# A weight stream laid out in 32 regions of HBM instead of 128

## The chip, the cores and the metric

The kernel runs on the 8 cores of one Trainium2 chip. Each core executes the same program on arrays of its own. The metric is the device time of the slowest core in microseconds (us). All data is 32-bit floating point.

## What is computed

The reference is one decoder layer over 256 positions and 2048 channels. Three sub-layers follow one another, each ending in a LayerNorm of `ALPHA * x + sublayer(x)`:

```python
proj = x @ w_in
y_nsa = nsa_attention(...) @ w_branch_nsa          # compressed, selected and sliding-window attention
y_mla = mla_attention(...) @ w_branch_mla          # low-rank keys and values, rotary key
mg = jax.nn.sigmoid(proj[..., OFF_MERGE:]).reshape(B, T, N_BRANCHES, D)
mix = (mg[:, :, 0] * y_nsa + mg[:, :, 1] * y_mla) @ w_mix_out
x = layer_norm(ALPHA * x + mix)
x = layer_norm(ALPHA * x + memory_attention(x, mem, ...))    # 4 heads, 256 memory tokens
x = layer_norm(ALPHA * x + peer_ffn(x, ...))                 # top 16 of 128 x 128 experts, 8 heads
```

Each core computes 32 of the 256 tokens. The weights of all products have to pass through each core once, and the rows of the chosen experts (tables `peer_u` and `peer_v`) are gathered for each token.

## The kernel before

**The stream.** All dense weights of the layer are cut into units of 128 partitions x 2048 numbers (8 KiB for a partition, 1 MiB in all). `weight_stream` puts the 185 units (`WEIGHT_UNITS`) side by side, in the order in which TensorE uses them, into one array `stream` of 128 rows. Row p holds what partition p gets of every unit, so a row is 185 x 8 KiB = 1480 KiB long, and the same columns of two neighbouring partitions lie 1480 KiB apart in HBM. Every core has its own copy of the array.

**The transfers.** SyncE (SP) issues the transfers in the order of the units (L469 to L476). A planner, `slots_of_units`, gives each a place among 18 slots of SBUF (`t_ring`, `t_ring_flat`, `t_ring_mid`), and joins 2 or 4 neighbouring units into one transfer where neighbouring slots are free: `WIDTH` says how many. There are 77 transfers, 13 of one unit, 42 of two and 22 of four. A partition's piece of one transfer is therefore 8, 16 or 32 KiB without a gap. Before a transfer, `wait_slot_free` lets SP wait until TensorE has used what lay in the slot.

**The order of the work.** TensorE waits in `landed` for the transfer that holds its next unit. In the first quarter the units are used by matmuls over all 256 tokens (`turned_unit`, L570, and `plain_unit`, L583), woven with quick units over the core's own 32 tokens (`quick_unit`, L535). Later nearly all are quick units. After the last unit (mix and memory projections, then the query of the expert layer), GpSimd (POOL) issues indirect DMAs (L1360) that gather 16 KiB of `peer_uv` for each partition, a row of `peer_u` and one of `peer_v`, the last few 8 KiB at a time; VectorE takes the dot products (L1303), and TensorE sums the rows of `peer_v` (L872).

**What else moves.** `x_all` and `mem_t` are 2 MiB each and come in on SP's queue too; small constants come in at the start.

Of the kernel before, what the change touches and what calls it, by code (L numbers as in the profile page):

```python
# [26 lines left out]
P = 128  # L27
# [26 lines left out]
UNIT = 2048  # L54
# [44 lines left out]
WEIGHT_UNITS = len(STREAM)  # L99
# [46 lines left out]
def slots_of_units():  # L146

    freed = {k: k - SLOTS for k in range(SLOTS)}
    slots, before, width = [], [], {}
    events = {start for start, _, _ in CLOSED}  # L150
    u = 0
    while u < UNITS_ALL:
        for start, group, until in CLOSED:
            for k in group if u == start else ():
                if until is None:
                    del freed[k]
                else:
                    freed[k] = until
        slot = min(freed, key=freed.get)
        taken = (slot,)  # L160
        for group in TOUCHING:
            n = len(group)
            patience = n if n == 2 else 7
            if (len(taken) == 1 and slot in group and 2 <= u and u + n <= WEIGHT_UNITS and not events & set(range(u + 1, u + n))
                    and (n == 2 or QUADS_FROM <= u < QUADS_TO)
                    and all(k in freed and freed[k] <= max(freed[slot] + patience, -1) for k in group)):
                taken = group
        if u in HELD and len(HELD[u][0]) == 2:
            taken = min((group for group in TOUCHING if len(group) == 2 and all(k in freed for k in group)),
                        key=lambda group: max(freed[k] for k in group))  # L170
        width[u] = len(taken)
        for k in taken:
            slots.append(k)
            before.append(max(freed[j] for j in taken))
        for k in taken:
            freed[k] = u
            u += 1
    return slots, before, width


SLOT, FREE_AFTER, WIDTH = slots_of_units()
# [60 lines left out]
def layer_kernel(nc, a, out):  # L242
    ctx = ExitStack()
    with ctx:
# [12 lines left out]
        def sem(name):  # L257
            return ctx.enter_context(nc.semaphore(name))

        (ring,), (_, x_all, mem_t, x_own, q_t, qn_t, o_nsa, o_mla, merge_nsa, bias) = overlay(  # L260
            "ring", (RING + 6) * UNIT, [("ring", [P, RING + 6, UNIT], F32)],
            [("ring_only", [P, RING, UNIT], F32), ("x_all", [P, KD, T], F32), ("mem_t", [P, KD, T], F32)]
# [94 lines left out]
        unit_in = [sem(f"unit_in{k}") for k in range(SLOTS)]  # L357
# [63 lines left out]
        def place(unit):  # L421

            return slots[SLOT[unit]]

        def place_of_all(unit):

            n = WIDTH[unit]
            return place(unit) if n == 1 else ring[:, SLOT[unit]:SLOT[unit] + n, :].rearrange("p k c -> p (k c)")

        def wait_slot_free(eng, unit):  # L430

            last = FREE_AFTER[unit]
            if last < 0:
                return
            if last < WEIGHT_UNITS:
                eng.wait_ge(used, last + 1)
            elif HELD[last][0] == "u":
                eng.wait_ge(dotted, HELD[last][1] + 1)
            else:
                eng.wait_ge(used, WEIGHT_UNITS + HELD[last][1] + 1)  # L440
# [21 lines left out]
        @block.sync  # L462
        def _(sp):

            sp.dma_start(x_all[:, :, :], a["x_all"]).then_inc(x_in, 16)
            sp.dma_start(x_own[:, :, :], a["x_own"]).then_inc(own_in, 16)
            for u in range(WEIGHT_UNITS):
                if u == MEM_FROM:

                    sp.wait_ge(used, max(n for n in range(u) if SLOT[n] in SLOT_MEM) + 1)  # L470
                    sp.dma_start(mem_t[:, :, :], a["mem_t"]).then_inc(mem_in, 16)
                if u in WIDTH:
                    wait_slot_free(sp, u)
                if u not in WIDTH:
                    continue
                sp.dma_start(place_of_all(u), a["stream"][:, u * UNIT:(u + WIDTH[u]) * UNIT]).then_inc(unit_in[SLOT[u]], 16)  # L476
                if u == 0:
                    for dst, src in const_loads:
                        sp.dma_start(dst, src).then_inc(const_in, 16)
            sp.wait_ge(normed, 1)  # L480
            sp.dma_start(out, res3[:, :]).then_inc(stored, 16)
            sp.wait_ge(stored, 16)
# [530 lines left out]
        def _(dve):  # L1013
# [222 lines left out]
            def sixteen(lists):  # L1236

                for v, _, s in lists:
                    ins = dve.max(v[:, 0:8], s)
                chain.link(ins)  # L1240
                for v, at, s in lists:
                    ins = dve.max_index(at[:, 0:8], v[:, 0:8], s)
                chain.link(ins)
                for v, _, s in lists:
                    ins = dve.match_replace(s, v[:, 0:8], s, -3e38)
                chain.link(ins)
                for v, _, s in lists:
                    ins = dve.max(v[:, 8:16], s)
                chain.link(ins)
                for v, at, s in lists:  # L1250
                    ins = dve.max_index(at[:, 8:16], v[:, 8:16], s)
                chain.link(ins)
# [116 lines left out]
def units_of(w, slices):  # L1369

    k, n = w.shape
    return w.reshape(k // (slices * P), slices, P, n).transpose(0, 2, 1, 3).reshape(-1, P, UNIT)


def weight_stream(i):
    w_in = i["w_in"][0]
    off_kv, off_gate = D, D + 6 * 2 * HD
    off_mla_q = off_gate + 3 * HEADS
    off_mla_kv = off_mla_q + HEADS * (NOPE + ROPE)
    off_merge = off_mla_kv + KV_RANK + ROPE  # L1380
    mla_q = w_in[:, off_mla_q:off_mla_kv].reshape(D, HEADS, NOPE + ROPE)
    kv = [w_in[:, off_kv + 256 * k:off_kv + 256 * (k + 1)] for k in range(6)]
    gate_cols = w_in[:, off_gate:off_mla_q].reshape(D, 3, STEPS, GRP).transpose(0, 3, 2, 1).reshape(D, 3 * HEADS)
    small = np.concatenate([w_in[:, off_mla_kv + KV_RANK:off_merge], gate_cols,
                            np.zeros((D, P - ROPE - 3 * HEADS), np.float32)], 1)
    parts = {"small": units_of(small, KD), "cmp": units_of(np.concatenate([kv[0], kv[1]], 1), 4),
             "ks": units_of(np.concatenate([kv[2], kv[4]], 1), 4), "vs": units_of(np.concatenate([kv[3], kv[5]], 1), 4),
             "w1k": units_of(i["cmp_k_w1"][0], 8), "w1v": units_of(i["cmp_v_w1"][0], 8),
             "ckv": units_of(w_in[:, off_mla_kv:off_mla_kv + KV_RANK], 4),
             "r0": units_of(mla_q[:, :, NOPE:NOPE + HALF].reshape(D, -1), 4),  # L1390
             "r1": units_of(mla_q[:, :, NOPE + HALF:].reshape(D, -1), 4),
             "mk": units_of(i["mem_w_k"][0], 4), "mv": units_of(i["mem_w_v"][0], 4), "mq": units_of(i["mem_w_q"][0], 4)}
    columns = {"q": w_in[:, 0:D], "n": mla_q[:, :, 0:NOPE].reshape(D, -1), "a": w_in[:, off_merge:off_merge + D],
               "b": w_in[:, off_merge + D:off_merge + 2 * D], "nb": i["w_branch_nsa"][0], "mb": i["w_branch_mla"][0],
               "mix": i["w_mix_out"][0], "mo": i["mem_w_o"][0], "pq": i["peer_w_query"][0]}
    for name, w in columns.items():
        for c in range(4):
            parts[f"{name}{c}"] = units_of(w[:, 512 * c:512 * (c + 1)], 4)
    uk = i["mla_w_uk"][0].reshape(KV_RANK, STEPS, GRP, NOPE).transpose(1, 3, 2, 0).reshape(STEPS, 1, P, UNIT)
    uv = i["mla_w_uv"][0].reshape(4, P, STEPS, 512).transpose(2, 1, 0, 3).reshape(STEPS, 1, P, UNIT)  # L1400
    for s in range(STEPS):
        parts[f"uk{s}"], parts[f"uv{s}"] = uk[s], uv[s]
    units = np.stack([parts[n][m] for n, m in STREAM])
    return units.transpose(1, 0, 2).reshape(P, -1)


def shared_arrays(i):
# [40 lines left out]
```

## Time and profile before

| | |
|---|---|
| median of 3 runs | 801.05 us (798.64 to 802.38) |
| the profiled execution | 802.91 us |
| its span, slowest core (core 0) | 800.5 us |
| spans of the 8 cores | 794.7 to 800.5 us |
| moved by DMA on core 0 | 267.63 MB, mean 334 GB/s |
| TensorE busy (matmul) | 523.0 us, 65% of the span |
| VectorE, ScalarE, GpSimd busy | 26%, 8%, 6% of the span |

The span runs from the first to the last instruction of a core; the execution's own time is 2.4 us longer. The share of the DMA engines is the mean over the 16 engines of a core: at 1.00 each has a packet in flight all the time. It says that they are occupied, not that they run at their best rate.

### The profile page before, as it was taken

The numbers are of one execution on the slowest core, as the hardware profiler recorded it, in microseconds if no ns is written. First come the engines' busy times: TensorE is split into PE (matmuls) and PEld (weight loads), VectorE is DVE, ScalarE is ACT, GpSimd is POOL, SyncE is SP. The second block draws the span as 40 slices with busy tenths as digits, with TensorE's granted clock in tenths as the row PEclk, the third lists the DMA queues.
The fourth block names the chain that finished last, engine by engine and source line by source line (L and its number), as shares of the span: only waits on it lengthen the run. The fifth ranks groups of instructions, "written<-read, shape, count | busy, mean of one in ns | idle before, by whom it ended". The sixth has DMA issues, their size and how long they took to land.

```text
span 800.5 us, 7378 instructions; the slowest of 8 cores (794.7 to 800.5 us)
## 1 busy us (share of the span) xinstructions
PE 523.0 (65%) x3160; PEld 235.2 (29%) x3160; DVE 209.4 (26%) x499; ACT 62.5 (8%) x166; POOL 51.2 (6%) x50
## 2 busy tenths in 40 slices
PE   1999999789786776579949545477754443322333
PEld 1876753343242322236613101123321000000000
DVE  0101000221221111010010110143595953344445
ACT  0000000210320010010000000001112000000001
POOL 1010000001000000000000000000030441111200
PEclk9999999889998787788988867699887555555555
DMA  8999999999899999999999999999999999999993
GB/s 268 345 337 336 342 334 342 350 342 339 288 315 341 339 345 351 344 343 345 343 348 342 346 350 338 345 345 346 342 340 350 343 346 341 347 339 350 343 342 142
DMA packets 18287, 267.63 MB, mean 334 GB/s; under 512 B 2742, under 2 KB 3227, under 8 KB 3792
## 3 DMA queue, kind: packets, MB, share of 16 engines
q1 hardware_dynamic: 12384, 199.15, 72.2%
q0 software_dynamic: 5296, 67.84, 24.6%
q8 instruction: 25, 0.41, 0.2%
q10 hardware_dynamic: 576, 0.18, 0.1%
q14 instruction: 6, 0.05, 0.0%
HBM read 266.88 MB, written 0.28 MB: 334 GB/s over the span
## 4 chain that ended last, share of the span: by engine, by line
DMA 56%; PE 38%; DVE 3%; ACT 2%; issue 1%; POOL 0%; SPq 0%; POOLq 0%; DVEq 0%; ACTq 0%
DMA t_ring<-stream 35%; DMA t_ring<-peer_uv,t_experts 16%; PE big L570 11%; PE acc L535 9%; PE big L583 9%; DMA t_ring<-peer_uv,t_last_rows 5%; PE big L708 2%; PE big L872 1%; PE acc L557 1%; DVE t_ring L1303 1%; PE big L631 1%; PE fold L524 1%; PE att L602 1%; ACT t_probs L908 1%; PE att L654 0%
## 5 line engine op out<-in xcount | busy, mean ns | idle before, releaser
L872 PE MATMUL big<-t_ring,t_diag 128*32 128x512 f32 x256 | 61.6, 1056 | 117.5 <-DVE t_diag L1309 99.3
L535 PE MATMUL acc<-t_ring,t_x_own 128*32 128x512 f32 x528 | 79.1, 694 | 38.0 <-DMA t_ring<-stream 38.0
L1303 DVE CUSTOM_DVE_ANT_0 t_ring<-t_ring,t_x_rep 128x2048 f32<-128x2048 f32 x32 | 73.3, 2291 | 71.7 <-DMA t_ring<-peer_uv,t_experts 71.0
L1030 DVE STREAM_TRANSPOSE t_partial<-acc 128x512 f32<-128x512 f32 (+1 forms) x37 | 25.9, 699 | 197.7 <-PE acc L535 177.1
L1360 POOL DMA_INDIRECT t_ring<-peer_uv,t_experts x30 | 37.4, 1248 | 513.2 <-DVE t_experts L1280 395.5
L570 PE MATMUL big<-t_x_all,t_ring 128*128 128x256 f32 x256 | 60.1, 395 | 0.0
L872 PEld LDWEIGHTS big<-t_ring,t_diag 128*32 128x32 f32 x256 | 6.5, 140 | 172.0 <-DVE t_diag L1309 149.6
L570 PEld LDWEIGHTS big<-t_x_all,t_ring 128*128 128x128 f32 x256 | 49.9, 198 | 11.5 <-issue 4.5
L583 PE MATMUL big<-t_ring,t_x_all 128*128 128x512 f32 x112 | 49.9, 599 | 0.0
L535 PE MATMUL acc<-t_ring,t_y_sum 128*32 128x512 f32 x128 | 21.7, 815 | 21.2 <-DMA t_ring<-stream 20.3
L535 PEld LDWEIGHTS acc<-t_ring,t_x_own 128*32 128x32 f32 x528 | 13.7, 117 | 63.8 <-issue 37.3
L535 PE MATMUL acc<-t_ring,t_x_t 128*32 128x512 f32 x160 | 23.6, 725 | 13.2 <-DMA t_ring<-stream 11.2
L583 PE MATMUL big<-t_ring,t_mem_t 128*128 128x512 f32 x64 | 31.0, 636 | 0.3 <-DMA t_ring<-stream 0.3
L570 PE MATMUL big<-t_mem_t,t_ring 128*128 128x256 f32 x128 | 30.1, 395 | 0.0
L535 PE MATMUL acc<-t_ring,t_o_mla 128*32 128x512 f32 x128 | 18.3, 711 | 17.9 <-DMA t_ring<-stream 17.9
L583 PEld LDWEIGHTS big<-t_ring,t_x_all 128*128 128x128 f32 x112 | 20.7, 190 | 29.3 <-issue 29.3
L570 PEld LDWEIGHTS big<-t_mem_t,t_ring 128*128 128x128 f32 x128 | 25.2, 200 | 6.1 <-issue 1.7
L535 PE MATMUL acc<-t_ring,t_o_nsa 128*32 128x512 f32 x128 | 18.0, 686 | 11.9 <-DMA t_ring<-stream 11.9
L708 PE MATMUL big<-t_ring,t_x_all 128*128 128x64 f32 x64 | 13.9, 422 | 17.0 <-DMA t_ring<-stream 17.0
L524 PE MATMUL fold<-t_partial,t_fold_m 128*32 128x128 f32 (+1 forms) x296 | 17.3, 308 | 3.8 <-DVE t_partial L1030 3.8
L1008 ACT ACTIVATE t_gelu<-t_dots 128x1 f32<-128x1 f32 x32 | 6.5, 203 | 162.8 <-DVE t_dots L1303 162.8
L524 PEld LDWEIGHTS fold<-t_partial,t_fold_m 128*32 128x32 f32 x296 | 8.8, 121 | 34.7 <-DVE t_partial L1030 17.9
(245 smaller groups left out, 426.7 us busy)
## 6 DMA issues: line engine op xcount, KB each, us to landing
t_ring<-stream SPq DMA_DIRECT2D x22, 4096.0 KB, 30.4
t_ring<-stream SPq DMA_DIRECT2D x42, 2048.0 KB, 28.2
t_ring<-stream SPq DMA_DIRECT2D x5, 1024.0 KB, 25.9
t_ring_mid<-stream SPq DMA_DIRECT2D x4, 1024.0 KB, 26.9
t_ring_flat<-stream SPq DMA_DIRECT2D x4, 1024.0 KB, 29.5
t_x_all<-x_all SPq DMA_DIRECT2D x1, 2048.0 KB, 9.7
t_mem_t<-mem_t SPq DMA_DIRECT2D x1, 2048.0 KB, 19.2
t_bias<-bias_rows POOLq DMA_DIRECT2D x4, 128.0 KB, 11.2
```

The costliest lines, as they stand in the source:

```text
L524: mm = pe.matmul(dst[i * TOK:(i + 1) * TOK, 0:blocks * TOK], fold_m[:, :], turned[:, :, i, :], start=True, stop=True)
L535: mm = pe.matmul(acc[lit(name) % 2][j * TOK:(j + 1) * TOK, :], tokens[:, GRP * m + j, :], w[:, j * 512:(j + 1) * 512], start=m == 0, stop= ...
L557: mm = pe.matmul(acc[lit(name) % 2][j * TOK:(j + 1) * TOK, 0:CMP_HID], flat[:, kv, pos, :], w[:, i * CMP_HID:(i + 1) * CMP_HID], start=pos ...
L570: mm = pe.matmul(big[b // 2][:, b % 2 * T:(b % 2 + 1) * T], w[:, j * 512 + b * P:j * 512 + (b + 1) * P], x[:, k, :], start=k == 0 and b % ...
L583: mm = pe.matmul(big[t][:, :], x[:, k, t * P:(t + 1) * P], w[:, j * 512:(j + 1) * 512], start=k == 0, stop=k == KD - 1)
L602: mm = pe.transpose(dst[:, b * P:(b + 1) * P], src[:, b * P:(b + 1) * P], ident[:, :])
L631: pe.matmul(big[1][:, 0:P], v, probs_t[:, (2 * b + t) * P:(2 * b + t + 1) * P], start=b == 0 and t == 0, stop=False)
L708: mm = pe.matmul(big[0][:, t * ROPE:(t + 1) * ROPE], x_all[:, k, t * P:(t + 1) * P], w[:, k * P:k * P + ROPE], start=k == 0, stop=k == KD - 1)
L872: mm = pe.matmul(big[1][q * TOK:(q + 1) * TOK, :], diag[:, pair % 2, j, :], rows[:, q * 512:(q + 1) * 512], start=pair + j == 0, stop=pair ...
L1030: dve.transpose(partial[:, n % 2, 0:cols], acc[n % 2][:, 0:cols]).then_inc(acc_taken[n % 2], 1)
L1303: dve.tensor_tensor_reduce(rows, rows, x2_rep[:, :], 1.0, 0.0, ALU.mult, ALU.add, dots[:, pair, j:j + 1]).then_inc(dotted, 1)
L1360: pool.indirect_dma_start(to, None, table, bass.IndirectOffsetOnAxis(ap=index, axis=0)).then_inc(rows_in[SLOT[unit]], 16)
```

## The change

The array `stream` becomes one of 32 rows ("regions"), each for four neighbouring partitions. Within a region the data of one transfer is together: the piece of the first partition, behind it that of the second, third and fourth, then the next transfer. So the four pieces of a transfer of 1, 2 or 4 units form one run of 32, 64 or 128 KiB, and regions are 4 x 1480 = 5920 KiB apart. The bytes, the transfers, their order, their waits and where they land in SBUF are the same; what each of the 128 partitions gets is the same. The source of each transfer is now written with three dimensions (32 regions, 4 partitions, columns), the destination still with two (128 partitions, columns). The host arranges the array before the launch.

```diff
@@ -473,7 +473,8 @@
                     wait_slot_free(sp, u)
                 if u not in WIDTH:
                     continue
-                sp.dma_start(place_of_all(u), a["stream"][:, u * UNIT:(u + WIDTH[u]) * UNIT]).then_inc(unit_in[SLOT[u]], 16)
+                rows = a["stream"][:, 4 * u * UNIT:4 * (u + WIDTH[u]) * UNIT].rearrange("g (i c) -> g i c", i=4)
+                sp.dma_start(place_of_all(u), rows).then_inc(unit_in[SLOT[u]], 16)
                 if u == 0:
                     for dst, src in const_loads:
                         sp.dma_start(dst, src).then_inc(const_in, 16)
@@ -1401,7 +1402,9 @@
     for s in range(STEPS):
         parts[f"uk{s}"], parts[f"uv{s}"] = uk[s], uv[s]
     units = np.stack([parts[n][m] for n, m in STREAM])
-    return units.transpose(1, 0, 2).reshape(P, -1)
+    rows = units.transpose(1, 0, 2).reshape(P // 4, 4, WEIGHT_UNITS, UNIT)
+    runs = [rows[:, :, u:u + WIDTH[u]].reshape(P // 4, -1) for u in WIDTH if u < WEIGHT_UNITS]
+    return np.concatenate(runs, 1)
```

## Rows read from the trace of the kernel before

**Rows 1.** The page: DMA share and rate in 40 slices of 20 us, and totals.

```profile
DMA  8999999999899999999999999999999999999993
GB/s 268 345 337 336 342 334 342 350 342 339 288 315 341 339 345 351 344 343 345 343 348 342 346 350 338 345 345 346 342 340 350 343 346 341 347 339 350 343 342 142
```

**Rows 2.** The page: queues of core 0 (packets, MB, share of 16 engines' span).

```profile
q1 hardware_dynamic: 12384, 199.15, 72.2%
q0 software_dynamic: 5296, 67.84, 24.6%
```

**Rows 3.** The page: the chain that ended last, by engine.

```profile
DMA 56%; PE 38%; DVE 3%; ACT 2%; issue 1%; POOL 0%; SPq 0%; POOLq 0%; DVEq 0%; ACTq 0%
```

**Rows 4.** Windows of core 0: us, busy times, granted clock, DMA share, GB/s.

```profile
20.00:200.00 180.00, 173.28 (x957) 103.62 (x960) 20.42 (x65) 12.71 (x35) 5.65 (x10) 0.97 0.99 341
...
300.00:380.00 80.00, 57.35 (x347) 29.41 (x344) 7.72 (x22) 5.42 (x15) 0.00 (x0) 0.79 1.00 347
500.00:580.00 80.00, 54.59 (x430) 22.13 (x426) 30.22 (x80) 7.12 (x14) 0.00 (x0) 0.86 0.99 345
660.00:780.00 120.00, 38.69 (x160) 4.04 (x160) 50.04 (x59) 3.95 (x20) 18.09 (x17) 0.50 0.99 344
```

**Rows 5.** Longer windows of core 0, same columns.

```profile
240.00:460.00 220.00, 157.75 (x975) 71.28 (x976) 23.43 (x58) 13.32 (x33) 0.00 (x0) 0.83 0.99 344
460.00:600.00 140.00, 85.90 (x678) 31.72 (x670) 52.35 (x165) 10.97 (x23) 6.67 (x7) 0.81 0.99 344
```

**Rows 6.** Window 300:380 on core 7, the highest of the eight cores, same columns.

```profile
300.00:380.00 80.00, 56.38 (x358) 29.17 (x351) 7.79 (x19) 5.09 (x15) 0.00 (x0) 0.83 1.01 350
```

**Rows 7.** Windows 200:220 and 220:240 of core 0, then 200:220 of core 1.

```profile
200.00:220.00 20.00, 15.02 (x87) 5.75 (x79) 5.14 (x21) 6.40 (x15) 0.00 (x0) 0.98 0.80 285
220.00:240.00 20.00, 17.46 (x136) 9.18 (x129) 5.59 (x20) 4.16 (x13) 0.00 (x0) 0.93 0.99 314
...
200.00:220.00 20.00, 15.02 (x77) 5.85 (x77) 5.14 (x21) 6.41 (x15) 0.00 (x0) 0.94 0.91 336
```

**Rows 8.** Window 200:220 of core 6, then of core 7.

```profile
200.00:220.00 20.00, 15.02 (x91) 5.86 (x82) 4.86 (x20) 6.08 (x15) 0.00 (x0) 1.00 0.80 280
...
200.00:220.00 20.00, 15.02 (x87) 6.38 (x85) 5.14 (x21) 6.68 (x16) 0.00 (x0) 0.91 0.97 367
```

**Rows 9.** DMA of window 220:800, core 0: packets and MB of the two queues.

```profile
DMA packets 11145, 195.22 MB, mean 337 GB/s; under 512 B 1248, under 2 KB 1248, under 8 KB 1376
...
q1 hardware_dynamic: 6228, 127.80, 63.8%
```

**Rows 10.** Issues of the stream by SP: duration ns min/median/max, and to landing.

```profile
L476 SPq DMA_DIRECT2D t_ring<-stream x69: 327/328/2598, 1.7 to 555.4; - x69
...
DMA to landing us min/median/max: 15.3/28.3/49.4
```

**Rows 11.** Issues of small constants by SP (L479), duration ns.

```profile
L479 SPq DMA_DIRECT2D t_ident<-c_ident x1: 820/820/820, 2.8 to 2.8; - x1
...
L479 SPq DMA_DIRECT2D t_pe_t<-pe_t x1: 451/451/451, 4.3 to 4.3; - x1
```

**Rows 12.** What SP waited for: us in total, times, longest us.

```profile
SPq L476 <- PE acc L535: 326.2, 47, 18.7
```

**Rows 13.** The chain in order of time: start us, us, what.

```profile
1.66 15.33 DMA t_ring<-stream
17.03 13.92 PE big L708 x64
```

## The prediction

> **What bounds the kernel now.** I read the page first: the slices of DMA share and rate, the queues, and the chain. The reader is to see that the DMA engines are occupied from the first slice to the last but one, that the rate stays between 334 and 351 GB/s with one gap at slices 10 and 11 [rows 1], and that over half of the chain is waiting for DMA [rows 3]. Two queues carry nearly everything: the stream's, 199.15 MB, and that of the gathers, 67.84 MB [rows 2].
>
> Next I asked what sets the rate. The windows by stage answer it, since the row length that HBM is read in differs between stages. From 20 to 200 us the stream comes in transfers of one and two units (pieces of 8 and 16 KiB): 341 GB/s. From 300 to 380 all are of four units (32 KiB): 347. From 500 to 580 all are of two units (16 KiB): 345. From 660 to 780 there is no stream, only gathered rows of 16 KiB from places that the data chooses: 344 [rows 4]. Over longer windows the 2 and 1 GB/s between the last three go away: 344 for 240 to 460, mostly four units, and 344 for 460 to 600, all two units [rows 5]. The totals say the same: the share of the 16 engines' span that a queue takes, by its bytes, is 72.2/199.15 = 0.363% per MB for the stream and 24.6/67.84 = 0.363% for the gathers [rows 2]. A stream from 128 long rows and a gather from scattered places cost an engine the same time per byte.
>
> Then, is this rate an engine's own best? No. At 200 to 220 us some cores pause because their ring is full: core 6 moves 280 GB/s and core 7 at the same time 367; core 0 moves 285 and core 1 336 [rows 7, 8]. What one core leaves, its neighbour takes: 280 + 367 = 647 for the pair. Both at once have about 2 x 344 = 688. So the two of a pair share something that ends near 690 GB/s, and one core's engines can go to at least 367. The bound is behind the engines, on the side of HBM.
>
> Last, where does time saved on DMA reach the end? Not before 200 us. From 20 to 200 TensorE is busy 173.28 of 180 us at a granted clock of 0.97 (of 2.4 GHz) [rows 4], so it sets the pace there, and the ring fills: at 200 to 220 core 0 uses 0.80 of its DMA time, that is, 0.20 x 20 = 4.0 us idle [rows 7]. Faster DMA before 200 would only make this pause longer. After 220 the DMA share is 0.99 and the engines wait for DMA. There core 0 still moves 195.22 MB, of which 127.80 MB are the queue of the stream [rows 9]; the remainder, gathers, isn't touched by the change.
>
> **The change part by part.** The sum is made against the profiled execution, 802.9 us (span 800.5 and 2.4 around it); the median is 801.05, 1.9 us less, and I give the forecast on the scale of the median.
>
> *Issue.* 77 transfers before, 77 after. The source gets a third dimension. An issue takes 328 ns in the median [rows 10]; those of small arrays at L479 took 451 to 820 ns in the same first microseconds [rows 11]. Lower bound 0. Upper bound the step from 328 to 820, 0.49 us per issue. I take 0, as bytes and rows stay, and the cover is large: SP waits 326.2 us for L535 alone [rows 12], and a transfer lands 28.3 us after its issue in the median [rows 10], behind others already queued. Only the first one is on the chain (1.66 to 17.0 us) [rows 13]; there the upper bound is 0.5 us. Were the cover gone, 77 x 0.49 = 38 us would show; it is not gone, as the engines hold some 28 us of queued work.
>
> *Descriptors.* Either each partition's piece stays one packet (8, 16, 32 KiB), or the reads are joined to longer ones, as the source now allows. Lower and upper bound come from the same rows: pieces of 16 KiB and of 32 KiB run at 345 and 347, over the longer windows at 344 both [rows 4, 5]. 0 us, at most the gain below.
>
> *Places in HBM.* This is the real content. A run without a gap becomes four times as long; the distance of 1480 KiB between a partition's piece and the next, which an engine bridges 128/16 = 8 times in a transfer, is bridged a quarter as often. What could it bring? From 16 to 32 KiB a doubling brought 0 (long windows) to 2 GB/s (short ones) [rows 4, 5], and gathers without any order cost nothing against it. So 32, 64 and 128 KiB should bring nothing. I take 344 GB/s as before: 0 us. Best bound: the stream after 220 runs at 350, the highest 80 us window of any core [rows 6]: 127.80/0.344 = 371.5 us against 127.80/0.350 = 365.1, a gain of 6.4 us. Worst bound: it runs at 334, the lowest slice without a pause [rows 1]: 127.80/0.334 = 382.6, a loss of 11.1 us; before 200 the loss of 180 x (341/334 - 1) = 3.8 us is covered by the 4.0 us of pause. On the whole -6.4 to +11.1 us.
>
> The Trainium skill has a sentence on this side (HBM Reference, Specifications): a pair of cores shares one HBM domain, about 358 GB/s for each when both stream. By that figure an estimate for the stream after 220 would be 127.80/0.358 = 357 us, 14.5 us less than now; the trace agrees on the sharing, and its best long window is 350.
>
> Sum: 0 (issue) + 0 (descriptors) + 0 (places) = no change: 802.9 on the scale of this execution, 801 on that of the median.
>
> **The rivals.**
>
> *A, no change (0.54).* As worked out. 799 to 803.
>
> *B, faster through longer runs (0.26).* For it: 20 to 200 us with the shortest pieces has the lowest rate, 341 against 344 to 347 [rows 4], and after 220 there is a slice of 315 (314 in the window 220 to 240) [rows 1, 7]; if these come from hopping between distant rows, they rise. Against it: the gathers hop most and run at 344. The part before 200 is hidden, so what counts is 127.80 MB: at 347 it is 368.3 us, 3.2 less (798); at 350 6.4 less (795). If besides the 30 GB/s missing in 220 to 240 come back, 20 x 30/344 = 1.7 us more: 793. It shows as faster from 4.0 us on, which needs a rate of 127.80/(371.5 - 4.0) = 348. The rule of the Trainium skill that fits is in DMA: Bandwidth & Descriptors, Latency and other measured facts: lock-stepped streams at row pitches of large powers of two lose rate, and tiles laid out contiguously don't. Neither 1480 nor 5920 KiB is a power of two, and no run here shows such a loss; by it B would be a small gain at best.
>
> *C, slower through places that meet (0.15).* All pieces of four units now begin on a multiple of 32 KiB (5920 = 185 x 32), those of two on 16 KiB; before, a partition's rows were shifted by 8 KiB against the next (1480 = 46 x 32 + 8), which spread the 16 engines of two cores over more positions as soon as they were out of step. If equal offsets make reads meet in one part of HBM, the rate falls after 220, where nothing covers it. Against it: gathered rows begin on multiples of 16 KiB and run at 344. Price: 340 GB/s is +4.4 us, the point from which it shows; 334 is +11.1 (812).
>
> *D, slower through another split over the engines (0.05).* If a source of 32 rows and a destination of 128 are shared out to the 16 engines differently from 128 and 128, engines may get in each other's way on the side of SBUF. The trace doesn't show such a transfer at this size. Best case nothing; worst, if engines block one another in twos: a core has shown 367 GB/s [rows 8], half is 184, and 199.15 MB take 1082 us instead of 579, some 500 us more. I put the little chance that it has at any price over +11 us. The Trainium skill (DMA: Bandwidth & Descriptors, Why a DMA increments its semaphore by 16 and not by 1) says that as many engines, up to 16, are used as divide the slowest dimension of both sides; 32 and 128 both give 16. By this rule no engine falls out.
>
> **How the numbers follow.** A measurement of this kernel tells a change from none at about 0.5%, 4 us: 797 to 805. A gives "same" nearly always (0.50 of its 0.54, the remainder to either side). B lies below 797 with 0.15 and within the band with 0.11; C above it with 0.12 and within with 0.03; D above. Faster 0.15 + 0.02 = 0.17, same 0.50 + 0.11 + 0.03 = 0.64, slower 0.12 + 0.05 + 0.02 = 0.19. That is more certain than one execution allows, since a rate 1.1% off is enough to leave the band and the slices differ by 5%: I move 0.10 out of the band, 0.07 of it to faster, as a longer run is the one thing that the change surely makes. Faster 0.24, same 0.54, slower 0.22. The range takes in B to 793 and its uncertainty of 2 us, and C to 812: 791 to 812, leaving out D and the ends of B and C. A alone would be 797 to 805.
>
> **What would show each step.** Right: windows 240:460, 460:600 and 660:780 stay at 343 to 346 GB/s, the pause at 200 to 220 stays some 4 us on core 0, issues take 0.3 to 0.5 us, q1 keeps 72% of the span. B: 240:460 and 460:600 at 348 or more while 660:780 stays at 344, and a longer pause at 200. C: the same windows at 340 or less, and no pause at 200. D: a stream far under 334 with DMA share at 1.00. What would prove me wrong is a rate of the stream that differs from that of the gathers, which the execution before doesn't show.

## The result, and the profile after

The change is slightly slower: a median of 803.81 us against 799.74 us of the kernel before, 8 runs each. Two of the 8 with the change took 834 us; the other six have a median of 803.1 us, 3.4 us more than before, ratio 1.0042 (1.0028 to 1.0056). The forecast was 801 us and no change. A repetition gave 1.0052 (1.0034 to 1.0070), one on a third chip 1.0061 (1.0038 to 1.0085).

The two profiled executions hide it. The one after took 802.46 us, the one before 802.91 us, which is the longest of its 8 runs. So one trace against one trace can't show this difference; the page of after has nearly the slices of [rows 1] and the queues of [rows 2]:

```profile
GB/s 270 345 330 338 347 329 337 344 343 343 277 319 347 348 336 351 347 346 347 345 345 351 340 350 339 343 342 340 347 349 340 340 347 351 342 346 351 350 337 147
DMA packets 18287, 267.63 MB, mean 335 GB/s; under 512 B 2742, under 2 KB 3227, under 8 KB 3792
...
q1 hardware_dynamic: 12384, 199.15, 72.3%
q0 software_dynamic: 5296, 67.84, 24.5%
```

The windows of after don't show it either. These are core 0, to be read against [rows 5] and the first row of [rows 7]:

```profile
240.00:460.00 220.00, 153.38 (x975) 69.45 (x977) 23.42 (x58) 13.32 (x33) 0.00 (x0) 0.84 1.00 346
460.00:600.00 140.00, 83.26 (x670) 30.21 (x662) 54.27 (x170) 10.97 (x23) 6.67 (x7) 0.82 0.99 343
200.00:220.00 20.00, 15.02 (x76) 5.67 (x75) 5.14 (x21) 6.40 (x15) 0.00 (x0) 0.95 0.87 304
```

By the signs that the prediction names, this execution reads as "right": 346 and 343 GB/s, and a pause of 0.13 x 20 = 2.6 us. That the stream lost rate is read below, from traces of another chip on which both layouts were traced side by side.

The packets are as many as in [rows 2]: each partition's piece stays one packet of 8, 16 or 32 KiB, although the source would now allow longer reads. What did change is the issue. These are the stream's issues by SP after (duration ns min/median/max), to be read against [rows 10], and the chain at the start against [rows 13]:

```profile
L477 SPq DMA_DIRECT2D t_ring<-stream x69: 534/535/2982, 1.7 to 557.9; - x69
```

```profile
1.67 15.66 DMA t_ring<-stream
17.33 0.04 issue
17.38 13.92 PE big L709 x64
```

An issue went from 328 to 535 ns, 207 ns more, inside the bounds of 0 and 492 ns that the prediction set. The first landing, the only one with no cover, came 0.3 us later.

**The measure that the experiments need.** Ratios are of the slowest core. In some executions two or more cores run some 25 us longer than the others at a lower clock, whatever the kernel, which left several comparisons without a usable ratio. Therefore each comparison below also has a number for pairs: of each execution the mean span of the two cores of a pair, only where neither is over 1.2% above the lowest pair of that kernel; averages by pair, this kernel minus the one before, with a 95% interval. It compares like with like within one chip. For the change it is +4.4 +- 0.5 us (30 pairs against 114) and +4.1 +- 0.6 us. Where a limit of 1.0% or 1.5% instead of 1.2% moves a small number by more than 0.3 us, the text says so.

### The profile page after: what moved, and what is told of

Same layout as the page of the kernel before. It is cut to its first block, busy times and chain, and to the rows that moved or that the text cites. A ratio compares the mean times of both kernels' runs of the same rounds, so it can differ in the third digit from the quotient of the medians.

```text
span 799.9 us, 7378 instructions; the slowest of 8 cores (795.6 to 799.9 us)
## 1 busy us (share of the span) xinstructions
PE 534.1 (67%) x3160; PEld 239.9 (30%) x3160; DVE 209.8 (26%) x499; ACT 62.5 (8%) x166; POOL 52.8 (7%) x50
## 4 chain that ended last, share of the span: by engine, by line
DMA 52%; PE 41%; DVE 3%; ACT 2%; issue 1%; POOL 0%; SPq 0%; POOLq 0%; DVEq 0%; ACTq 0%
DMA t_ring<-stream 31%; DMA t_ring<-peer_uv,t_experts 16%; PE big L571 11%; PE big L584 11%; PE acc L536 10%; DMA t_ring<-peer_uv,t_last_rows 5%; PE big L709 2%; PE big L873 1%; PE acc L558 1%; DVE t_ring L1304 1%; PE big L632 1%; PE fold L525 1%; PE att L603 1%; ACT t_probs L909 1%; PE att L655 0%
## 5 line engine op out<-in xcount | busy, mean ns | idle before, releaser
L1361 POOL DMA_INDIRECT t_ring<-peer_uv,t_experts x30 | 39.0, 1299 | 509.4 <-DVE t_experts L1281 399.0
L536 PE MATMUL acc<-t_ring,t_y_sum 128*32 128x512 f32 x128 | 24.1, 899 | 19.0 <-DMA t_ring<-stream 18.1
L584 PE MATMUL big<-t_ring,t_mem_t 128*128 128x512 f32 x64 | 34.8, 700 | 0.3 <-DMA t_ring<-stream 0.3
L536 PE MATMUL acc<-t_ring,t_o_mla 128*32 128x512 f32 x128 | 20.8, 796 | 15.7 <-DMA t_ring<-stream 15.7
L536 PE MATMUL acc<-t_ring,t_x_t 128*32 128x512 f32 x160 | 25.2, 782 | 5.8 <-DMA t_ring<-stream 3.9
L584 PEld LDWEIGHTS big<-t_ring,t_mem_t 128*128 128x128 f32 x64 | 13.5, 221 | 19.1 <-issue 17.5
```

Of the source, the lines that this page charges most:

```text
L536: mm = pe.matmul(acc[lit(name) % 2][j * TOK:(j + 1) * TOK, :], tokens[:, GRP * m + j, :], w[:, j * 512:(j + 1) * 512], start=m == 0, stop= ...
L584: mm = pe.matmul(big[t][:, :], x[:, k, t * P:(t + 1) * P], w[:, j * 512:(j + 1) * 512], start=k == 0, stop=k == KD - 1)
L1361: pool.indirect_dma_start(to, None, table, bass.IndirectOffsetOnAxis(ap=index, axis=0)).then_inc(rows_in[SLOT[unit]], 16)
```

## The experiments

**The change once more.**

> The changed kernel once more, beside the kernel before. Before this run it measured 1.0042 (1.0028 to 1.0056) against the kernel before, and each issue of the stream took 535 ns instead of 328. Theory I (issue: the third dimension of the source costs 207 ns per transfer, and a part of it isn't covered) and theory P (places: four pieces in one run make HBM slower) both expect 1.003 to 1.006 again. Theory N (no effect, the first measurement was drift of the chips) expects 0.998 to 1.002.

Ratio 1.0052 (1.0034 to 1.0070), pairs +4.4 +- 0.5 us, and +4.2, +4.5, +4.0, +4.9 us in the four pairs one by one. It isn't drift (theory N falls).

**The old places with a source of three dimensions.** The edit:

```diff
-sp.dma_start(place_of_all(u), a["stream"][:, u * UNIT:(u + WIDTH[u]) * UNIT])
+rows = a["stream"].rearrange("(g i) c -> g i c", i=4)[:, :, u * UNIT:(u + WIDTH[u]) * UNIT]
+sp.dma_start(place_of_all(u), rows)
```

> The old array of 128 rows with the same addresses as before, but each transfer's source written with three dimensions, as the change writes it. Theory I: issues take 535 ns and the time is 1.003 to 1.006 of before, all of the change's loss. Theory P: issues take 535 ns too, but the time is 1.000 (0.998 to 1.002), since addresses decide.

1.0003 (0.9989 to 1.0018), but an issue took 328 ns: rows at one equal distance are folded back to 128. So it tested nothing of the issue and became a second copy of the kernel before (pairs +0.3 +- 0.4 us). It is of use as such: same chip, same job as the changed kernel above. Here are both on core 0, windows as in [rows 4, 5]. First the copy of the kernel before:

```profile
20.00:200.00 180.00, 173.29 (x957) 102.41 (x957) 20.41 (x65) 12.72 (x35) 5.65 (x10) 0.97 1.00 337
240.00:460.00 220.00, 151.36 (x965) 68.18 (x968) 23.44 (x58) 13.33 (x33) 0.00 (x0) 0.84 1.00 341
460.00:600.00 140.00, 85.47 (x678) 31.80 (x670) 51.88 (x162) 10.98 (x23) 6.68 (x7) 0.83 1.00 337
660.00:780.00 120.00, 36.98 (x156) 4.02 (x160) 52.33 (x60) 4.05 (x20) 18.18 (x17) 0.50 0.99 342
```

And the changed kernel:

```profile
20.00:200.00 180.00, 173.29 (x968) 103.81 (x968) 20.41 (x65) 12.70 (x35) 5.66 (x10) 0.98 1.00 334
240.00:460.00 220.00, 148.22 (x956) 67.22 (x948) 23.05 (x58) 13.32 (x33) 0.00 (x0) 0.84 0.99 338
460.00:600.00 140.00, 88.47 (x666) 32.70 (x666) 44.51 (x130) 10.97 (x23) 5.73 (x6) 0.76 1.00 338
660.00:780.00 120.00, 37.27 (x156) 4.03 (x160) 51.78 (x60) 4.05 (x20) 19.28 (x18) 0.50 1.00 341
```

The last number of a row is the rate. Gathers (660 to 780) run at 342 and 341, the same. The stream loses 3 GB/s from 20 to 200 and 3 from 240 to 460, at a DMA share of 0.99 or 1.00: the engines are as occupied, and each byte takes longer. From 460 to 600 this core shows 337 and 338, where the other three that I read show 341, 341, 339 before and 338, 338, 337 after. Over cores 0, 2, 4 and 6, the window 240 to 460 has 340.5 on average before and 337.5 after. With the prediction's own sum, 127.80 MB at these rates take 375.3 and 378.7 us (an estimate): 3.4 us of the 4.4. The remainder can come from the part before 200, where the rate falls from 337.5 to 333.8 (four cores), which is 180 x (337.5/333.8 - 1) = 2.0 us, and where the pause of this chip is short. These are rows 180:200 and 200:220 of core 2, first of the copy of before, then of the changed kernel:

```profile
180.00:200.00 20.00, 20.00 (x97) 7.61 (x96) 3.40 (x9) 0.55 (x2) 2.70 (x5) 1.00 1.03 345
200.00:220.00 20.00, 15.02 (x79) 5.62 (x75) 5.14 (x21) 6.40 (x15) 0.00 (x0) 0.97 0.93 313
```

```profile
180.00:200.00 20.00, 20.00 (x89) 7.53 (x82) 3.40 (x9) 0.56 (x2) 2.70 (x5) 1.00 1.02 334
200.00:220.00 20.00, 15.37 (x75) 5.72 (x73) 5.14 (x21) 6.40 (x15) 0.00 (x0) 0.86 1.02 348
```

The pause of 0.07 x 20 = 1.4 us is gone with the changed kernel, and TensorE's busy time in the window is 15.37 instead of 15.02 us at a lower clock: the cover that the prediction counted on, 4.0 us on one core of another chip [rows 7], is smaller here.

**Whole transfers in one block.**

```diff
+rows = a["stream"][0:1, P * u * UNIT:P * (u + WIDTH[u]) * UNIT].rearrange("o (p c) -> (o p) c", p=P)
+runs = [rows[:, u:u + WIDTH[u]].reshape(1, -1) for u in WIDTH if u < WEIGHT_UNITS]
```

> The places alone, and further than the change: each transfer is one run of 1, 2 or 4 MiB in HBM, and its source has two dimensions again (128 pieces of 8, 16 or 32 KiB, one behind the other). Theory I: issues 328 ns and a time of 0.998 to 1.002 of before. Theory P: slower, at least as much as the change, 1.004 or more, as even more pieces stand together. If longer runs help (the rival of the prediction), 0.99 to 0.996.

Issues took 328 ns, the time was 1.0037 (1.0022 to 1.0051), pairs +3.0 +- 0.4 us. A layout with the cheap issue also loses: places alone are enough. The rival of a gain through longer runs falls too: here a run is 1 to 4 MiB, and it is slower.

**Regions 8 KiB longer.**

```diff
-    return np.concatenate(runs, 1)
+    return np.concatenate(runs + [np.zeros((P // 4, UNIT), np.float32)], 1)
```

> The changed kernel with each of the 32 regions 8 KiB longer (5928 KiB apart instead of 5920), so that pieces of 16 and 32 KiB no longer all begin on multiples of their own length. Issue is as in the change, 535 ns. If equal offsets are what costs (rival C of the prediction), the time comes back to 0.999 to 1.001 of before. Theory I: no different from the change, 1.003 to 1.006.

1.0024 (1.0010 to 1.0038), pairs +1.7 +- 0.4 us (+1.7, +1.8, +1.7, +1.9). It lies between both expectations: 8 KiB of padding per region, with nothing else changed, take back 2.7 of 4.4 us. So most of the loss hangs on where the regions begin, and 1.7 us stay. The rate says the same. This is core 0 on the same chip:

```profile
240.00:460.00 220.00, 150.85 (x960) 68.23 (x958) 23.42 (x58) 13.32 (x33) 0.00 (x0) 0.82 1.00 341
460.00:600.00 140.00, 90.73 (x682) 32.83 (x682) 48.11 (x147) 10.97 (x23) 5.74 (x6) 0.78 1.00 339
```

Over cores 0, 2, 4 and 6 the window 240 to 460 is back at 340.5 GB/s, as before the change, and 460 to 600 has 338.8, between the changed kernel (337.8) and the copy of the kernel before (339.5). The distance of 5928 KiB differs from 5920 in more than one way: pieces no longer all begin on multiples of 16 or 32 KiB, and no two regions share their offset within 512 KiB any more. This run doesn't tell which of the two counts.

**The issue alone, done properly.** Every four old rows are followed by 8 KiB of padding.

```diff
+rows = a["stream"][:, 0:4 * WEIGHT_UNITS * UNIT].rearrange("g (i c) -> g i c", i=4)
+sp.dma_start(place_of_all(u), rows[:, :, u * UNIT:(u + WIDTH[u]) * UNIT])
```

> The run of the old places with a source in three dimensions, done again so that the third dimension stays: in the first try it was folded away and an issue took 328 ns, which made that run a second copy of the kernel before (1.0003). Now every four rows are followed by 8 KiB of padding, so that the 128 rows can't be one dimension; within four rows the distance is the old 1480 KiB. Theory I (issue): issues 535 ns and 1.003 to 1.005 of before. Theory P (places): issues 535 ns and 0.998 to 1.002.

Its issues:

```profile
L477 SPq DMA_DIRECT2D t_ring<-stream x69: 534/535/2932, 1.7 to 569.7; - x69
```

0.9998 (0.9987 to 1.0009), pairs +0.4 +- 0.6 us. The 207 ns per issue cost nothing that shows; theory I falls. Two cautions hold for this run and the next three. The pairs of this chip spread over more than 1.2% in ordinary executions (804 to 816 us), so the limit cuts into them: with 1.0% instead, this run's number is +1.1, with 1.5% it is -0.2. And on this chip TensorE is granted less clock early. Page of this run:

```profile
PEclk9988888889989887778887867688795555555555
DMA  8999999999399999999999999999999999999994
GB/s 263 347 336 338 345 323 335 343 334 309 109 313 346 337 345 352 346 348 342 347 346 340 347 345 343 339 343 343 346 345 343 342 352 346 339 342 348 347 344 146
```

The clock is at 8 tenths from 40 to 180 us, and slice 10 falls to 109 GB/s where [rows 1] have 288. On this core (core 1) the DMA share is 0.52 from 200 to 220 and 0.79 from 220 to 240, a pause of (0.48 + 0.21) x 20 = 13.8 us. So on this chip what a layout loses before 200 us should be covered, and only the loss behind it can show; for the change that would be 3.4 us by the sum above. The change itself was not timed on this chip.

**Old rows 1504 KiB apart.**

```diff
-    return units.transpose(1, 0, 2).reshape(P, -1)
+    rows = units.transpose(1, 0, 2).reshape(P, -1)
+    return np.concatenate([rows, np.zeros((P, 3 * UNIT), np.float32)], 1)
```

> The kernel before with three units of padding at the end of each of the 128 rows: rows 1504 KiB apart (47 x 32) instead of 1480. Source in two dimensions, 328 ns. Now all pieces of one transfer begin at the same offset within 32 KiB, as in the change, but each piece stands alone. Theory P1 (equal offsets cost): 1.003 to 1.005. Theory P2 (it is that pieces stand one behind the other): 0.998 to 1.002.

1.0010 (0.9998 to 1.0022), pairs +0.4 +- 0.7 us (0.0 with a limit of 1.5%, +0.7 with 1.0%): equal offsets within 32 KiB alone cost nothing that shows. This layout says something on 512 KiB too. The 128 pieces of one transfer lie here at 16 offsets within 512 KiB, 8 pieces at each (16 x 1504 = 47 x 512). In the change the pieces of a transfer of four units do exactly the same; in the kernel before they lie at 64 offsets, 2 at each. So the set of offsets that the large transfers of the change have costs nothing that shows when the pieces stand apart.

**One block, neighbours apart.**

```diff
+rows = a["stream"][0:1, P * u * UNIT:P * (u + WIDTH[u]) * UNIT].rearrange("o (i g c) -> (o g) i c", i=4, g=P // 4)
```

> As the run with whole transfers in one block of 1, 2 or 4 MiB, but within the block the four pieces of neighbouring partitions stand 32 pieces apart, and piece 1 of all 32 groups comes first, then piece 2 and so on. Theory P2a (one engine reading on and on through a run costs): back to 0.998 to 1.002. Theory P2b (all sixteen engines reading in one block of HBM costs, whatever the order): 1.003 to 1.005, as whole transfers had 1.0037.

Inconclusive: the ratio is 1.0055 (1.0022 to 1.0087), the pairs give +0.7 +- 0.9 us (+1.1 to +1.2 with the other limits). The slowest cores were later, the typical pair was not.

**Transfers of four units alone.** They come from an array of their own:

```diff
+if WIDTH[u] == 4:
+    rows = a["quads"][:, n:n + 16 * UNIT].rearrange("g (i c) -> g i c", i=4)
+else:
+    rows = a["stream"][:, n:n + WIDTH[u] * UNIT]
```

> The change for the 22 transfers of four units alone (an array of 32 regions for them), the 55 others from an array of 128 rows as before (776 KiB apart). If runs of 128 KiB cost and shorter ones don't, 1.003 to 1.005 and the loss stands in 240 to 460 us. If it is the smaller pieces that lose, 0.999 to 1.001 and the window from 20 to 200 keeps the rate of before. If both lose alike, about 1.002.

1.0040 (1.0024 to 1.0056) from 4 runs; pairs +0.1 +- 0.8 us, or +1.1 +- 1.3 with a limit of 1.5%: again the two measures part. The edit also does more than it says. The 32 regions of the new array are 22 x 128 = 2816 KiB apart, which is 5.5 x 512, so the 128 pieces of a transfer lie at 8 offsets within 512 KiB, 16 at each, where the change has 16 offsets with 8 at each. So the run neither isolates the change for these transfers nor settles how much of the loss they carry.

**Transfers of one and two units alone**, in two comparisons on different chips (the edit is the mirror of the last).

> The other half of the run with quads alone (1.0040): the 55 transfers of one and two units come from an array of 32 regions, the 22 of four units from 128 rows (712 KiB apart). If the whole loss belongs to the transfers of four units, 0.998 to 1.001. If pieces of every length lose, 1.002 or more.

> The change for the transfers of one and two units alone, done again, as the first comparison was disturbed and gave no ratio. Whole loss with the transfers of four units: 0.998 to 1.001. Pieces of every length lose: 1.002 or more.

No ratio in either; pairs +1.7 +- 0.7 and +1.4 +- 0.7 us. It is tempting to put these 1.5 us down to the small transfers. The traces don't let me: from 240 to 460 us, where 15 of the 19 transfers issued are of four units and so still come from rows, the eight cores of the first comparison run at 338 to 340 GB/s, while the regions of two on the same chip (next run) have 340 to 342 on the four cores whose pairs count (0, 1, 4 and 5). Those rows now lie 712 KiB apart instead of 1480, and that may cost something of its own. How the loss splits between small and large transfers stays open.

**Regions of two partitions**, in two comparisons.

```diff
-a["stream"][:, 4 * u * UNIT:4 * (u + WIDTH[u]) * UNIT].rearrange("g (i c) -> g i c", i=4)
+a["stream"][:, 2 * u * UNIT:2 * (u + WIDTH[u]) * UNIT].rearrange("g (i c) -> g i c", i=2)
```

> The change with 64 regions, each for two neighbouring partitions: runs of 64 KiB for four units instead of 128. If the length of a run sets the loss, about half of it, 1.001 to 1.003. If any joining of neighbours does it all, 1.004 to 1.005.

> 64 regions of two partitions, done again for the same reason. Loss by the length of a run: 1.001 to 1.003. Any joining of neighbours: 1.004 to 1.005.

Pairs -0.6 +- 0.6 and -0.6 +- 0.8 us. The first comparison also has a ratio, 1.0275 (1.0245 to 1.0305), which isn't used, for the reason given with the measure. Joining two neighbours costs nothing. The issues of both runs take 535 ns in the median, as in the change. So these runs, on two chips without the long pause, also show that the dearer issue costs nothing, and better than the run made for it. Neither of my two expectations (half of the loss, all of it) held.

**Old rows 1536 KiB apart** (seven units of padding instead of three).

> The kernel before with rows 1536 KiB apart (3 x 512) instead of 1480: every piece of a transfer, of all 128 partitions, now begins at the same offset within 512 KiB, and each stands alone. It shows whether equal offsets can cost at all: if they do (what 1504 KiB, equal within 32 KiB, left at 1.0010 with an interval from 0.9998 to 1.0022), clearly slower, 1.005 or more. If only the joining of pieces costs, 0.998 to 1.002.

Lowest run 850.44 us against 809.12 us, pairs +39.6 +- 1.8 us, +39.0 to +40.9 in each of the four. Two windows of core 2:

```profile
240.00:460.00 220.00, 147.57 (x927) 69.55 (x920) 23.47 (x60) 15.18 (x39) 0.00 (x0) 0.80 1.00 317
660.00:780.00 120.00, 44.05 (x172) 5.06 (x171) 67.03 (x111) 8.82 (x31) 28.12 (x21) 0.50 1.00 340
```

The stream falls to 317 GB/s with every piece still alone and the DMA share at 1.00, while the gathers keep 340; the eight cores have 308 to 318 in the first window and 340 or 341 in the second. So the distance between rows can cost by itself, nine times what the change costs, when all 128 rows share one offset within 512 KiB. With 8 rows at each of 16 offsets (1504 KiB) nothing showed. The Trainium skill has the rule (DMA: Bandwidth & Descriptors, Latency and other measured facts): copies at row pitches of large powers of two lose rate, and a few KiB of padding restore it. The trace agrees that the distance decides, and shows that it need not be a power of two: 1536 is 3 x 512.

**Old rows 1484 KiB apart**, in two comparisons (half a unit of padding).

> The kernel before with rows 1484 KiB apart, so that the pieces begin at more different offsets (steps of 4 KiB instead of 8 within 32 KiB). If spread offsets help, 0.996 to 0.998, which would be faster than both kernels. If offsets don't matter at this level, 0.999 to 1.001.

> The kernel before with rows 1484 KiB apart, done again. Spread offsets help: 0.996 to 0.998. They don't at this level: 0.999 to 1.001.

No ratio in either; pairs +1.7 +- 0.6 and +0.6 +- 1.0 us. No gain. The first is a loss beyond its interval, and cores 0 to 3 run at 338 or 339 GB/s from 240 to 460 us, below the 340 to 342 of the regions of two on this chip. Yet here no two rows share an offset within 512 KiB, and no pieces are joined. So the distance of 1480 KiB is a good one that its neighbour doesn't beat, and a loss of some 1.5 us needs neither equal offsets nor joined pieces.

**Regions 5940 KiB apart.**

> The change with regions 5940 KiB apart instead of 5920. With 5920 all regions begin on multiples of 32 KiB and regions 16 apart at the same offset within 512 KiB (16 x 5920 = 185 x 512); with 5940 no two of the 32 share an offset within 512 KiB. Equal offsets within 512 KiB cost 5% and more where all 128 pieces had them (the run with rows 1536 KiB apart). If they are also what the change lost by: 0.999 to 1.001. If the joining of pieces costs by itself: 1.002 to 1.005.

No ratio; pairs +1.5 +- 0.8 us, as with 5928 KiB (+1.7). It lies again between the two expectations. Two other distances that avoid the equal offsets agree: against the +4.4 us of the change on another chip, about 2.8 us go and about 1.6 stay.

**Regions of two, 2976 KiB apart, and the change beside them.**

```diff
-    return np.concatenate(runs, 1)
+    return np.concatenate(runs + [np.zeros((P // 2, 2 * UNIT), np.float32)], 1)
```

> Regions of two partitions (64 regions), which cost nothing at a distance of 2960 KiB (92.5 x 32), now 2976 KiB apart (93 x 32): runs as long as before, but all pieces of four units begin on multiples of 32 KiB, as in the change. Undisturbed pairs of cores are compared by their spans, where two runs of the regions of two gave -0.4 and -0.6 us. If equal offsets make the loss: +1.5 us or more. If it needs the joining of four: -1 to +0.7.

> The change on the same chip, as the measure for it: +3.5 to +5 us by the spans of undisturbed pairs (+4.4 in the first repetition) if the loss is a property of the layout; under +2 if it depends on the chip and where arrays lie in it.

Regions of two at 2976 KiB: 1.0014 (0.9980 to 1.0048), pairs +0.7 +- 0.8 us, between both expectations, at most a trace of the effect. (The pairs of the first run of regions of two give -0.6, not the -0.4 that the expectation names.) The change on the same chip: 1.0061 (1.0038 to 1.0085), pairs +4.1 +- 0.6 us. From 240 to 460 us its eight cores run at 338.1 GB/s on average, those of the regions of two at 340.4. On the three chips where it was timed the change loses alike. Pieces of four units begin at the same 16 offsets within 512 KiB as in the change, so equal offsets alone don't make its loss.

## Why the prediction was wrong

*Right.* The bound: the rate of the stream behind occupied engines. On the chip with traces of both layouts, the rates of the stream account for the whole difference. The issue: it did get dearer, by 207 ns, was priced between 0 and 492 ns and put under cover; the run with the dear issue and the old places (0.9998) and the regions of two (-0.6 us twice, with the same dear issue) show that the cover holds. The descriptors: packets and sizes are the same. Rival D didn't come up: the rates of the stream stay within about 1% of before, where engines blocking one another in twos would have halved them.

*Wrong.* The term "places in HBM", taken as 0 us. It is +4.4 us. I had argued that the rate doesn't depend on where pieces stand, since pieces of 16 and 32 KiB and scattered gathers all came to 344 GB/s [rows 4, 5]. These rows compare lengths of pieces, and one kind of irregular order. None of them compares regular distances, and that is what the change alters. Gathers were the worst witness: their places are irregular, and they kept 340 to 343 GB/s on all cores of both layouts side by side, and 340 or 341 where the stream fell to 317. The price was in the text, with rival C: at 340 instead of 344 GB/s, 1.1% less, +4.4 us. Measured were 0.9% less (340.5 to 337.5) and +4.4 us. That the two times are the same is in part luck: the rate after 220 accounts for 3.4 us, and the rest fits the part before 200, which C's price took as covered. I gave C 0.15.

*C in its detail* is only half borne out. It said that equal offsets within 32 KiB make reads meet. With single rows 1504 KiB apart, equal within 32 KiB, no loss clear of the interval showed (+0.4 +- 0.7 us). What the runs support is: one offset within 512 KiB for all 128 rows costs (1536 KiB: +39.6 us), and most of the change's loss goes with another distance between regions (5928 and 5940 KiB: +1.7 and +1.5 instead of +4.4). That the change loses by offsets shared within 512 KiB is not shown, and two runs speak against it as the only reason. Transfers of four units have 16 offsets with 8 pieces at each in four layouts: the change (+4.4), whole transfers in one block (+3.0), single rows 1504 KiB apart (+0.4 +- 0.7, on a chip where by the sum 3.4 us could show) and regions of two 2976 KiB apart (+0.7 +- 0.8). The same offsets cost only where four pieces or more stand together, and why they should is open.

*Cover.* The prediction let 4.0 us of pause absorb any loss before 200 us. On the chip of the first repetition core 2 had 1.4 us, and lost all of it. The pause depends on the chip as well as on the kernel: it was 13.8 us where the granted clock from 20 to 200 us was 0.89 (core 1 of the run with the dear issue), and small on the chip where it was 0.97 and the stream came at 338 instead of 341 GB/s. As cover it should have had a range.

*The neighbour.* The step that a core takes what its neighbour leaves was read too strongly. [rows 7, 8] show 280 + 367 = 647 and 285 + 336 = 621 GB/s for the two pairs, less than the 688 of both together. What they do show is that one core can move 367 GB/s, so that 344 isn't the best of its engines.

*Rival B* fell: neither four pieces in one run nor a whole transfer in one block was faster.

*The forecast of "same"* at 0.54 was stated for a band of 0.5%, and the first 0.4% does lie in it; but its interval excludes no change, the other two chips gave 0.5% and 0.6%, and the sign was missed. The time, 803.1 to 803.8 us, lies within the stated 791 to 812, but the range was made by B and C, not by the sum of nothing but zeros.

*Open.* Which property of the distance costs; what the remaining 1.6 us of the joined four are, as rows 1484 KiB apart lost as much once (+1.7) with every piece alone; how the loss splits between transfers of four units and smaller ones, as both parts also changed distances; and whether a block with neighbours apart loses, where ratio and pairs disagree. No version beat the kernel before: regions of two, at -0.6 twice with intervals of 0.6 and 0.8 us, come nearest and can hardly be told from it.

## What to carry to other kernels

When a kernel is bound by the rate of its loads, the places of the loads in memory are a term of the sum, and no row about the length of pieces prices it; a padding of a few KiB on the row distance tests it in one run. Longer runs without a gap weren't a gain in this kernel, whose pieces are 8 KiB and more. The distance to return to is the one that measures best: 1480 KiB was not beaten, and a padding of 4 KiB on it was no gain. Before calling a term zero because two kinds of traffic run alike, ask whether either has the regularity that the change introduces.

## What the runs showed of the hardware

- A source that needs a third dimension made an issue on SP 535 instead of 328 ns; where the dimensions could be folded, it stayed at 328. Neither cost time, under some 28 us of queued transfers.
- Rows 1536 KiB apart cost 39.6 us of 805, with the stream at 308 to 318 GB/s from 240 to 460 us, where copies of the kernel before have 339 to 341 on another chip, and the DMA share unchanged at 1.00. That share doesn't tell a slow byte from a fast one.
- Equal kernels on other chips had medians of 799.74, 809.6 and 817.22 us, 7.6 us and more apart, where the whole effect is 3.4 to 4.4 us: only comparisons within one chip could show 0.4%.
